# First block of a three-layer network: the rotary swap, the order of VectorE's steps and the compressed networks' small matmuls are changed

### What does this kernel compute?

```python
def partial_rope(x, pos):                       # ROT_DIM = 16, half = 8
    ...
    x1, x2 = xf[..., :half], xf[..., half:ROT_DIM]
    rot = jnp.concatenate([x1 * cos - x2 * sin, x2 * cos + x1 * sin], axis=-1).astype(x.dtype)
    return jnp.concatenate([rot, x[..., ROT_DIM:]], axis=-1)

def compress_blocks(kv, pe, w1, w2, idx):       # 31 blocks of 32 tokens, stride 16
    blk = kv[:, idx] + pe[None, None, :, None, :]
    hid = jax.nn.silu(jnp.einsum('bnlgd,ldh->bngh', blk, w1))
    return jnp.einsum('bngh,hd->bngd', hid, w2)

def first_block(...):
    h = rms_norm(x, mix_norm_g[l])
    proj = h @ w_in[l]
    u, q, kv, nsa_g, merge_g = jnp.split(proj, split_at, axis=-1)
    ...
    q = partial_rope(rms_norm(q, q_norm_g), positions)          # 4 tiles of 128 rows here
    kc = compress_blocks(k_cmp, ...); vc = compress_blocks(v_cmp, ...)
    ks = partial_rope(rms_norm(k_sel, k_norm_g[1]), positions)  # 1 tile
    kw = partial_rope(rms_norm(k_win, k_norm_g[2]), positions)  # 1 tile
    ...
```

### What was edited?

The six head tiles' rotary swap no longer runs as a matmul: SyncE issues four transfers of 8 rows per tile from `tmp` to a new buffer `turned1`, which VectorE zeroes once. The sign goes into the sine table, and `cosp` gets two buffers. VectorE reads tile n out of its bank before it rotates tile n-3, where it rotated first. The inputs of the compressed networks (`blocks`) are formed at tiles 7 and 8 and no longer at 4 and 6. The networks' 32 matmul instructions per tile (16 calls) run in two halves, behind the fourth block of the high part and behind the fourth block of the low part, and no longer in one piece between high and low part. Weight loads 8 to 15 are issued one by one, between the swaps.

```diff
+            def turn_small(i):
+                sp.wait_ge(rot_in, i + 1)
+                if i >= 2:
+                    sp.wait_ge(rot_read, i - 1)
+                for h in (0, 64):
+                    for a, b in ((h, h + 8), (h + 8, h)):
+                        sp.dma_start(turned1[a:a + 8, i % 2, :], tmp[b:b + 8, i % 2, :]).then_inc(turn1_landed[i % 2], 16)
+            for t in (8, 9):
+                load(t, t)
+            for i in range(6):
+                turn_small(i)
+                load(10 + i, 10 + i)
...
-            def rotate(n):
-                pe.wait_ge(rot_in, rot_of[n] + 1)
-                if rot_of[n]:
-                    pe.wait_ge(rot_read, rot_of[n])
-                mm(ROT[:, :], rot1, tmp[:, rot_of[n] % 2, :], start=True, stop=True).then_inc(rot_ready, 1)
...
-            def compress(c):
-                pe.wait_ge(R["blk_ready"], c + 1)
-                if c:
-                    pe.wait_ge(R["hid_ready"], c)
-                for l in range(16):
+            def compress(c, half):
+                if half == 0:
+                    pe.wait_ge(late_landed, 16 * 7)
+                    pe.wait_ge(R["blk_ready"], c + 1)
+                    if c:
+                        pe.wait_ge(R["hid_ready"], c)
+                for l in range(8 * half, 8 * half + 8):
...
-                xk(Count(n), Count(n), mid=lambda: after(n), lag=5 if n < 6 else 1)
+                xk(Count(n), Count(n), mid=lambda: after(n), lag=5 if n < 6 else 1,
+                   slots=[lambda: compress(n - 9, 0), lambda: compress(n - 9, 1)] if n in (9, 10) else None)
...
+            dve.memset(turned1[:, :, :], 0.0)
...
             def rotated(i, dst):
-                dve.wait_ge(rot_ready, i + 1)
-                tt(tmp2[:, 0:S], ROT[:, :], sin[:, :], ALU.mult).then_inc(rot_read, 1)
+                dve.wait_ge(turn1_landed[i % 2], 64 * (i // 2 + 1))
+                tt(tmp2[:, 0:S], turned1[:, i % 2, :], sin[:, :], ALU.mult).then_inc(rot_read, 1)
...
-                if 2 <= n - 3 < 8:
-                    rotated(n - 5, dsts[n - 5])
                 if 2 <= n - 2 < 8:
                     normed(n - 2, gains[n - 4])
                 take(Count(n), Count(n), ybuf[:, n % 2, :])
-                if n in (4, 6):
+                if 2 <= n - 3 < 8:
+                    rotated(n - 5, dsts[n - 5])
+                if n in (7, 8):
                     dve.wait_ge(shift_landed, 8 * 16)
-                    blocks(n // 2 - 2, ("pe_k", "pe_v")[n // 2 - 2])
+                    blocks(n - 7, ("pe_k", "pe_v")[n - 7])
```

More of the change, by code:

```diff
@@ L259, in build @@
         sq8 = big("sq8", 36, [P, KD, S])
-        cosp = big("cosp", 40, [P, S])
+        cosp = big("cosp", 40, [P, 2, S])
         redb = big("redb", 42, [P, S])
+        turned1 = big("turned1", 26, [P, 2, S])
         probs = big("probs", 16, [P, 4, S])
@@ L319, in build @@
         shift_landed = sem("shift_landed")
+        turn1_landed = [sem(f"turn1_landed{i}") for i in range(2)]
         turn_landed = [sem(f"turn_landed{i}") for i in range(2)]
@@ L429, in turn_halves @@
                         sp.dma_start(turned[a:a + 32, i % 2, :], ybuf[b:b + 32, i % 2, :]).then_inc(turn_landed[i % 2], 16)
-            done = 8
+            def turn_small(i):
[10 more added lines that the diff above has]
+                load(10 + i, 10 + i)
+            done = 16
             for l in range(LAYERS):
@@ L642, in _ @@
             norm_of = {2: 1, 3: 2, 4: 3, 5: 4, 6: 5, 7: 6}
-            rot_of = {n: i for i, n in enumerate((2, 3, 4, 5, 6, 7))}
             tr_of = {12: 0, 13: 1, 14: 2}
@@ L680, in pool_mix @@
                 mm(MIXB[i][:, :], poolw[:, 3 - i, :], tmp[:, i % 2, :], start=True, stop=True).then_inc(R["pool_psum"], 1)
-            def compress(c):
-                pe.wait_ge(R["blk_ready"], c + 1)
-                if c:
-                    pe.wait_ge(R["hid_ready"], c)
-                for l in range(16):
+            def compress(c, half):
[5 more added lines that the diff above has]
+                for l in range(8 * half, 8 * half + 8):
                     x_ = mm(POOLB[:, 0:2 * N_CMP], w1t[c][:, l, :],
                             blk[c][:, l, :, :].rearrange("p g n -> p (g n)"), start=l == 0, stop=l == 15)
-                x_.then_inc(R["hid_psum"], 1)
+                if half:
+                    x_.then_inc(R["hid_psum"], 1)
             def compress_out(c):
@@ L701, in after @@
                     head_stats(n - 2)
-                if n - 3 in rot_of:
-                    rotate(n - 3)
                 if n - 1 in tr_of:
                     turn(n - 1)
[L706 to L709, removed]
                 if n in (10, 11):
@@ L725, in after @@
                     pe.wait_ge(rot_in, 7)
-                    pe.wait_ge(rot_read, 6)
                     pe.wait_ge(root_ready, 8)
@@ L1486, in normed @@
                 dve.drain()
-                tt(cosp[:, :], tmp[:, i % 2, :], cos[:, :], ALU.mult).then_inc(rot_in, 1)
+                tt(cosp[:, i % 2, :], tmp[:, i % 2, :], cos[:, :], ALU.mult).then_inc(rot_in, 1)
             def rotated(i, dst):
-                dve.wait_ge(rot_ready, i + 1)
-                tt(tmp2[:, 0:S], ROT[:, :], sin[:, :], ALU.mult).then_inc(rot_read, 1)
+                dve.wait_ge(turn1_landed[i % 2], 64 * (i // 2 + 1))
+                tt(tmp2[:, 0:S], turned1[:, i % 2, :], sin[:, :], ALU.mult).then_inc(rot_read, 1)
                 dve.drain()
-                tt(dst, tmp2[:, 0:S], cosp[:, :], ALU.add)
+                tt(dst, tmp2[:, 0:S], cosp[:, i % 2, :], ALU.add)
             dsts = [kk[:, 0, :], kk[:, 1, :]] + [qall[:, c, :] for c in range(4)]
@@ L1542, in key_end @@
             def key_end():
-                dve.wait_ge(rot_ready, 7)
+                dve.wait_ge(rot_ready, 1)
                 tt(csq[:, 0:31], STAT[:, 64:95], ends(sin), ALU.mult)
@@ L2082 @@
         for i in range(8):
-            consts[h + 8 + i, C["rot1"] + h + i] = -1.0
+            consts[h + 8 + i, C["rot1"] + h + i] = 1.0
             consts[h + i, C["rot1"] + h + 8 + i] = 1.0
@@ L2089 @@
     inv1 = (500000.0 ** (-(np.arange(8) * 2.0 / 16))).astype(np.float32)
-    consts[:, C["inv1"]] = np.where(p < 16, inv1[p % 8], 0.0)
+    consts[:, C["inv1"]] = np.where(p < 8, -inv1[p % 8], np.where(p < 16, inv1[p % 8], 0.0))
     inv2 = np.float32(1) / (np.float32(10000) ** (np.arange(0, 64, 2, dtype=np.float32) / np.float32(64)))
```

### Where does the old version spend its time?

How to read it: one execution, slowest core, us unless ns; L and a number is a source line. 1 busy time by engine, 2 the same in 40 slices (tenths; PEclk the granted TensorE clock), 3 DMA queues, 4 the chain that set the end, 5 groups by cost and what they waited for, 6 DMA issues and landing times.

```text
span 1921.2 us, 29986 instructions
## 1 busy us (share of the span) xinstructions
PE 1874.6 (98%) x8654; PEld 1505.5 (78%) x8654; DVE 852.5 (44%) x1316; ACT 739.2 (38%) x1172; POOL 1111.7 (58%) x1318
## 2 busy tenths in 40 slices
PE   7999999999999999989999999999989999999996
PEld 6876668888888888767888888887767888888885
DVE  7677643455555122766433232121766442323213
ACT  5245553432323223566433322222556432223222
POOL 4442236567766665855556566665865555665664
PEclk9999999999999999999999999999999999999998
DMA  7111112222222332321232222332321222222232
GB/s 249 66 55 45 49 51 99 99 88 98 98 98 99 107 100 99 105 69 59 88 99 98 97 89 98 107 101 101 100 74 60 87 94 97 94 98 98 99 109 87
DMA packets 52036, 178.14 MB, mean 93 GB/s; under 512 B 6512, under 2 KB 7664, under 8 KB 51696
## 3 DMA queue, kind: packets, MB, share of 16 engines
q1 hardware_dynamic: 51952, 177.09, 27.7%
HBM read 169.76 MB, written 2.10 MB: 89 GB/s over the span
## 4 chain that ended last, share of the span: by engine, by line
PE 84%; DVE 4%; issue 2%; POOLq 2%; ACT 2%; POOL 1%; DVEq 1%; DMA 1%; SPq 1%; ACTq 0%
PE bank L536 22%; PE bank L516 21%; PE bank L517 21%; PE bank L573 3%; PE bank L574 3%; PE bank L580 3%; POOLq L477 2%; POOL wl L459 1%; DMA turned<-ybuf 1%; PE bank L773 1%; PE bank L819 1%; PE bank L805 1%; PE bank L556 1%; SPq L429 1%; PE bank L550 1%
## 5 line engine op out<-in xcount | busy, mean ns | idle before, releaser
L459 POOL TENSOR_TENSOR wl<-raw,wh (+1 forms) x1252 | 1029.6, 854 | 737.0 <-ACT wh L1002 737.0
L1002 ACT ACTIVATE wh<-raw 128x1024 fp32r (+1 forms) x313 | 331.8, 1060 | 833.0 <-PE bank L536 692.9
L516 PE MATMUL bank<-xh,wh 128*128 128x512 f32 x1336 | 525.9, 394 | 0.0
L517 PE MATMUL bank<-xl,wh 128*128 128x512 f32 x1336 | 522.6, 391 | 0.0
L536 PE MATMUL bank<-xh,wl 128*128 128x512 f32 x1336 | 340.5, 394 | 0.0
L536 PEld LDWEIGHTS bank<-xh,wl 128*128 128x128 f32 x1336 | 249.7, 189 | 61.6 <-issue 11.1
L516 PEld LDWEIGHTS bank<-xh,wh 128*128 128x128 f32 x1336 | 252.2, 189 | 58.3 <-issue 5.0
L517 PEld LDWEIGHTS bank<-xl,wh 128*128 128x128 f32 x1336 | 252.3, 189 | 51.9
L516 PE MATMUL bank<-hh,wh 128*128 128x512 f32 x528 | 205.4, 389 | 0.0
L517 PE MATMUL bank<-hl,wh 128*128 128x512 f32 x528 | 205.4, 389 | 0.0
L1416 DVE TENSOR_TENSOR ybuf<-bank,rstd 128x512 f32<-128x512 f32 x95 | 65.3, 689 | 239.7 <-PE bank L536 237.6
(11 more groups left out here) (292 smaller groups left out, 2201.5 us busy)
## 6 DMA issues: line engine op xcount, KB each, us to landing
raw<-in_weights SPq DMA_DIRECT2D x313, 512.0 KB, 3.2
turned<-ybuf SPq DMA_DIRECT2D x64, 64.0 KB, 2.0
xs<-in_x SPq DMA_DIRECT2D x4, 512.0 KB, 7.3
out_t<-xs SPq DMA_DIRECT2D x8, 256.0 KB, 2.0
w1k<-in_w SPq DMA_DIRECT2D x1, 1024.0 KB, 9.4
w1v<-in_w SPq DMA_DIRECT2D x1, 1024.0 KB, 10.2
shifted<-kvraw SPq DMA_DIRECT2D x8, 124.0 KB, 2.4
posi<-in_positions SPq DMA_DIRECT2D x2, 256.0 KB, 8.4
```

The source lines that it names most:

```text
L459: x_ = pool.tensor_tensor(wl[:, :, :].rearrange("p s n -> p (s n)")[:, two], raw[:, cols((v % 4) * (CB * P) + h * part, part)], wh[:, :, : ...
L516: mm(b[:, :], w, kh(k), start=first and k == 0, stop=False)
L517: mm(b[:, :], w, kl(k), start=False, stop=False)
L1002: return act.activation(o, i, ACT.Copy, scale=scale)
```

### How fast was the old version?

| | before |
|---|---|
| median of 3 runs | 1922.26 us (1921.88 to 1922.32) |
| profiled execution's own time | 1923.04 us |
| its span | 1921.2 us |
| TensorE busy | 1874.6 us, 98% |
| VectorE, ScalarE, GpSimd busy | 852.5, 739.2, 1111.7 us |
| mean granted TensorE clock | 0.993 of full speed |
| TensorE busy in 60 to 120 us of the span | 10.00 in each 10 us |
| VectorE busy in 90 to 110 us of the span | 8.61 and 9.14 in each 10 us |

### What was expected?

TensorE was taken to set the pace from 60 to 120 us. Removed swaps (-4.7 us), two new waits (+0.9, +0.65) and switching (+0.1) summed to -3.05 us, so 1919.2 us, between 1917.6 and 1921.2.

### Faster or slower?

About level: a run takes 0.29% less time than it did.

| | before | changed |
|---|---|---|
| median of 8 runs | 1922.12 us (1921.14 to 1923.71) | 1916.24 us (1915.8 to 1917.54) |
| profiled execution's own time, span | 1923.04, 1921.2 us | 1916.25, 1914.4 us |
| TensorE busy, instructions | 1874.6 us, 8654 | 1867.7 us, 8642 |
| VectorE, ScalarE, GpSimd busy | 852.5, 739.2, 1111.7 us | 850.9, 738.8, 1113.7 us |
| mean granted TensorE clock | 0.993 | 0.993 |

The ratio is 0.9971 with a 95% interval of 0.9961 to 0.998: faster by 5.9 us. The forecast was 1919.2 us, between 1917.6 and 1921.2.

What follows compares the result with a forecast made beforehand.

Steps and rivals of the forecast that it cites:

- TensorE sets the pace where the change acts, and what leaves its list comes off the end: From 60 to 120 us TensorE is busy throughout, so time removed shortens the end unless it then meets a wait.
- Each swap is worth 0.97 us in tiles 6 to 9 and 0.86 us in tile 10, 4.7 us in all: Swap matmuls leaving TensorE's list in tiles 6 to 10 free 4 x 0.97 + 0.86 = 4.7 us of the chain.
- The swap of tile 5 frees nothing: In tile 5 TensorE already waited 0.56 us for pairs, hanging on ScalarE's root at 50.09 us; freed time lengthens that wait.
- Forming the inputs of the small networks at tile 4 or later: Moving blocks away from tile 4 gains nothing, since ScalarE's root follows the reading of tile 4, which does not move.
- Two new waits of TensorE: Tile 7's blocks on VectorE delay pairs by 0.9 us; tile 10's small matmuls wait 0.65 us for the first network's activation.
- The switching between small and large matmuls: Small matmuls in two groups cost the same as before, but switching may add 0.1 us.
- The transfers that swap the rows have a whole tile to land: The transfers replacing the swap matmuls have a whole tile to land; no cost was added for them.
- The sum, -3.05 us: Whole kernel: -4.7 + 0.9 + 0.65 + 0.1 = -3.05 us, so 1919.2 us.
- The way to the other side: From 90 to 110 us nearly full VectorE delays TensorE by 1.5 us in each of four tiles, giving 1925 us.

### Why was the prediction wrong?

**The main cause.** The measured gain of 5.9 us has two parts. In the first block (27 to 120 us of the span) the six swap matmuls left TensorE, which is busy throughout there, and 2.57 us of their time arrived at the end of the block. The other part, 3.3 us by the medians, comes for the most part from the two layers of the second network, 700 and 1300 us later. TensorE's list is 24 instructions shorter (12 matmuls and 12 weight loads), and so a fetch of instructions falls elsewhere: among the four transfers that turn the halves of a head tile (in the first layer it begins 2.4 us behind a rounding step of ScalarE, in place of 5.7 us ahead of the same step). The turned half is ready 1.1 us later (a wait of VectorE of 4.18 for 3.12 us in that layer), VectorE's step for it then falls behind four steps of GpSimd in place of among them (2.80 us for 3.25 us on GpSimd), and at the next head tile VectorE's two steps take 1.74 us in place of 2.79 us. With the list brought back to its old length by six swap matmuls of 2 columns that nobody reads, the kernel took 1920.32 us in place of 1916.24 us, and of that only 0.82 us lay in the first block; the two layers were 1.11 and 1.29 us longer, with the wait back at 3.15 us.

**TensorE sets the pace where the change acts, and what leaves its list comes off the end.** Right for the first block. With the matmuls put back alone it took 3.18 us more than in the changed kernel, and the whole 1923.29 us; with the transfers alone, in all else the kernel before, the whole took 1916.04 us.

**Each swap is worth 0.97 us in tiles 6 to 9 and 0.86 us in tile 10, 4.7 us in all, as the pieces of the chain that ended last are long.** A little too much. Tiles 6 and 7 became 0.84 us shorter each (7.78 to 6.94 us and 7.71 to 6.87 us), so 0.13 us of the chain's piece of 0.97 us stayed.

**The swap of tile 5 frees nothing, since TensorE waits there for VectorE's `pairs` anyway.** Nearly right: that wait grew from 0.56 to 1.30 us. Up to the end of that wait 0.51 us were still gained, 0.37 us of it ahead of the swap, where VectorE lost an idle piece of 0.51 us in which nothing was waited for. The 0.37 us are gained in the changed kernel and the four built from it, with the swap as transfers or as a matmul, and in none of those built from the kernel before, so they do not go with the swap. Forming the inputs of the small networks at tile 4 or later made little difference, as forecast: with them back at tile 4 TensorE's wait in tile 5 was 1.42 us.

**Two new waits of TensorE, 0.9 us for `pairs` in tile 8 and 0.65 us for the first small network's activation in tile 10.** Right in place, cause and size: 0.88 and 0.72 us. (The two times that the 0.65 us were read from, 88.25 and 88.81 us, differ by only 0.56 us.) The switching between small and large matmuls was put at 0.1 us and cost about 0.3 us: with the small matmuls in one group, in all else the changed kernel, the block was 1.05 us shorter, 0.72 us of it the wait.

**The transfers that swap the rows have a whole tile to land.** Right only because of VectorE's new order. In the kernel with the transfers alone, where VectorE rotates first as before, VectorE waited 3.19 us for them and TensorE 2.39 us for VectorE.

**The sum, -3.05 us.** This is where it failed. For the first block it is within 0.5 us of what was measured (2.57 us), in part by luck: the swaps were worth less and the switching cost more, and against that stood the 0.51 us gained up to tile 5, which no term held. But it was taken as the change of the whole time, as if 1800 us of unchanged program could only be shifted: what the change does behind the first block was put at nothing, without a reason. The traces show a further 0.86 and 1.90 us gained in the two layers (0.6 us of the latter peculiar to the one execution of the kernel before) and 0.40 us between them. Nothing in the diff acts on data or on order there.

**The way to the other side, VectorE making TensorE wait from 90 to 110 us by 1.5 us in each of four tiles.** It did not come. VectorE was late by 1.05 us at one readout (begun at 100.41 us, of a tile that TensorE ended at 99.36 us), and TensorE had no wait for it.

Four rivals for the part behind the first block are ruled out. The 24 transfers themselves: the kernel before with them, unread, took 1922.59 us, with the turned half as early as before. SyncE's longer list: the kernel before with it took 1921.66 us. A mere shift in time: with four more swap matmuls the first block took 3.5 us more, and the second wait stayed at 3.12 us in both layers. The stretches at half the granted clock: in layer 1 the mean granted clock is 0.96 with the short wait (81.81 us, before) and with the long one (80.95, 81.50 and 80.44 us).

What stays open: the fetch was never moved without a change of TensorE's list, and no run delays the transfer alone, so that the fetch and the late landing are the way from the list to the layers is read from nine traces, one of each kernel, which all agree, and not tested by itself. Nor is it shown why the late landing costs less than it gives back: it is on the chain that ended last in three of the six late layers, and off it in the other three. The gain per layer also varies: layer 1 was only 0.31 us shorter than before with the transfers alone, though its half came late as well. The kernel with the 2-column swaps accounts for 2.4 us in the layers; some 0.9 us of the 3.3 us stay unassigned, and the stretch between the layers differs among the executions by up to 2 us.

### What carries over to other kernels?

Lay two traces side by side by an instruction that every version has at the same place, and read the lead at each mark, before a gain is put down to the lines that were changed. Here that split 5.9 us into 2.6 us that can be kept by design and some 3 us that another change of TensorE's list can take away. When a step leaves an engine, keep its instruction with a tiny operand in one trial: this tells the time of the step from the effects of the list's length.

### What did the runs show of the hardware?

- A fetch of instructions is not free for data transfers. The fetches of queue 8 move 0.72 MB in 44 packets, 16 KB each. Where one falls among the four transfers of 64 KB that turn a head tile, the last of these lands 3.0 to 3.4 us after its issue in layer 1 in place of 2.0 us, and VectorE's wait for the half is 3.73 to 4.52 us in place of 3.12 to 3.15 us. The Trainium skill ("Runtime: NRT & Kernel Launch", "Instruction fetch mechanics") says that instructions come in blocks of 16 KiB by a DMA queue of the sequencer, and that the cost of crossing a block is mostly hidden. The packet size agrees, 16 KB each; the transfer beside the fetch paid about 1 us here.
- A later landing went with a shorter time. The three kernels with the late half took 80.44 to 81.50 us in layer 1 and 60.49 to 60.70 us in layer 2, the six without it 81.73 to 82.46 us and 61.95 to 62.59 us. In the six, GpSimd is on the chain that ended last there, with four steps that take 3.25 us while VectorE's steps fall among them; in the three the same steps take 2.8 us.
- Transfers of eight rows cost SyncE 0.63 us each (24 of them in the changed kernel, median 632 ns), as the 32-row ones cost 0.58 us. Four for a tile take 2.5 us to issue, and a VectorE that came for them at once waited 3.19 us.
